# Two of four weight-block sums per Strassen unit, made by ScalarE copies and accumulating transfers of GpSimd

## The edit

The sums that go to slots 3 and 4 are made in two steps: ScalarE copies a block into the slot (for index 4 with its sign turned), and GpSimd issues a transfer from SBUF to SBUF that adds a second block to it. The sum for slot 2 is now formed from slot 4 instead of slot 3. The order of the operands on ScalarE becomes 3, 4, 2, 5, and VectorE's remaining two sums move behind the low half of index 3.

```diff
+            for u in range(PLAIN, UNITS):
+                npair = pairs_of(u)
+                pool.wait_ge(w_copied, nth(2, u, 1))
+                pool.dma_start(wr_raw[3][:, 0:npair], w_block(u, 2, 2, npair), accum_op=ALU.add).then_inc(w3_added, 16)
+                pool.wait_ge(w_copied, nth(2, u, 2))
+                pool.dma_start(wr_raw[4][:, 0:npair], w_block(u, 1, 1, npair), accum_op=ALU.add).then_inc(w4_added, 16)
...
+            def w_copy(u, idx):
+
+                npair = pairs_of(u)
+                wait_w_pair(act, u, 2)
+                act.wait_ge(prod, slot_free(u, idx))
+                act.activation(wr_raw[idx][:, 0:npair], w_block(u, 2, 1, npair), ACT.Copy, scale=1.0 if idx == 3 else -1.0
+                               ).then_inc(w_copied, 1)
...
                 act.wait_ge(g_set, gated(k, 1))
+                w_copy(u + 1, 3)
                 silu(0)
-                w_op_hi(u + 1, 3)
-                w_op_hi(u + 1, 2)
-                w_op_hi(u + 1, 4)
+                w_copy(u + 1, 4)
                 act.wait_ge(g_set, gated(k, 2))
                 silu(2)
-                w_op_hi(u + 1, 5)
+                w_op_hi(u + 1, 3)
+                w_op_hi(u + 1, 4)
                 act.wait_ge(g_set, gated(k, 3))
                 silu(1)
+                w_op_hi(u + 1, 2)
+                w_op_hi(u + 1, 5)
                 w_op_hi(u + 1, 6)
...
-                for idx in (0, 1, 3, 2) if last_of_chunk(u) else (0, 1, 3, 2, 4, 5, 6):
+                for idx in (0, 1, 3, 4, 2) if last_of_chunk(u) else (0, 1, 3, 4, 2, 5, 6):
                     if w < DOWN_UNITS - 1:
+                        if idx == 3:
+                            w_copy(u + 1, 3)
+                            w_copy(u + 1, 4)
                         w_op_hi(u + 1, idx)
-                    if last_of_chunk(u) and idx > 0:
+                    if last_of_chunk(u) and idx in (1, 2, 3):
                         h_part_hi(u + 1, {1: 0, 3: 1, 2: 2}[idx])
...
                 if n == 1:
-                    dve.wait_ge(prod, slot_free(u, 3))
-                    dve.tensor_tensor(wr_raw[3][:, m], w_block(u, 2, 1, npair), w_block(u, 2, 2, npair), ALU.add
+                    dve.wait_ge(w4_added, 16 * (u - PLAIN + 1))
+                    dve.wait_ge(prod, slot_free(u, 2))
+                    dve.tensor_tensor(wr_raw[2][:, m], w_block(u, 2, 2, npair), wr_raw[4][:, m], ALU.subtract
                                       ).then_inc(s_sum, 1)
-                elif n == 2:
...
-                elif n == 3:
-                    dve.wait_ge(prod, slot_free(u, 4))
-                    dve.tensor_tensor(wr_raw[4][:, m], w_block(u, 1, 1, npair), w_block(u, 2, 1, npair),
-                                      ALU.subtract).then_inc(s_sum, 1)
...
                 w_op_lo(u + 1, 1)
-                w_sum(u + 1, 1)
-                w_sum(u + 1, 2)
-                w_op_lo(u + 1, 3)
                 second_sum(u, 4, sr[:, 2, :])
-                w_sum(u + 1, 3)
                 gate_scaled(u, 2, 2)
                 silu_scaled(k, 1, 0)
+                second_sum(u, 5, sr[:, 1, :])
+                w_op_lo(u + 1, 3)
+                w_sum(u + 1, 1)
                 w_op_lo(u + 1, 4)
-                second_sum(u, 5, sr[:, 1, :])
-                w_sum(u + 1, 4)
                 gate_scaled(u, 3, 1)
+                w_sum(u + 1, 2)
                 w_op_lo(u + 1, 2)
```

More of the change, by code:

```diff
@@ L91, in hybrid_trunk @@
 def hybrid_trunk(nc, a, o):
-    HI_AT = (1, 2, 4, 3, 5, 6, 7)
+    HI_AT = (1, 2, 5, 3, 4, 6, 7)
+    LO_IN_CHANGE = (1, 2, 4, 3, 5, 6, 7)
     LO_AT = (1, 2, 5, 3, 4, 6, 7)
@@ L142, in lo_at @@
         if u >= UP_UNITS and (u - UP_UNITS) % NQ < 2:
-            return HI_AT[idx]
+            return LO_IN_CHANGE[idx]
         return LO_AT[idx]
@@ L422, in hybrid_trunk @@
         mask_set = sem("mask_set")
-        reset_set = sem("reset_set")
         own_set = sem("own_set")
@@ L471, in hybrid_trunk @@
         gm_full = sem("gm_full")
+        w_copied = sem("w_copied")
+        w3_added = sem("w3_added")
+        w4_added = sem("w4_added")
         gm_set = sem("gm_set")
@@ L780, in _ @@
                                pattern=[[-1, P]], channel_multiplier=1).then_inc(ones_set, 1)
-            pool.memset(reset[:], 1.0).then_inc(reset_set, 1)
-            pool.wait_ge(reset_set, 1)
+            pool.memset(reset[:], 1.0).then_inc(ones_set, 1)
+            pool.wait_ge(ones_set, 5)
             pool.memset(reset[:].rearrange("p (b n) -> p b n", n=DEC)[:, 0:R // DEC:L // DEC, 0:1], 0.0
-                        ).then_inc(reset_set, 1)
+                        ).then_inc(ones_set, 1)
+            for u in range(PLAIN, UNITS):
[4 more added lines that the diff above has]
+                pool.dma_start(wr_raw[4][:, 0:npair], w_block(u, 1, 1, npair), accum_op=ALU.add).then_inc(w4_added, 16)
             pool.wait_ge(mix_in, MIX_IN)
-            pool.wait_ge(reset_set, 2)
+            pool.wait_ge(ones_set, 6)
             pool.wait_ge(own_set, 1)
@@ L824, in w_op_hi @@
                 else:
-                    act.wait_ge(s_sum, nth(4, u, {3: 1, 2: 2, 4: 3, 5: 4}[idx]))
+                    if idx == 3:
+                        act.wait_ge(w3_added, 16 * (u - PLAIN + 1))
+                    elif idx == 4:
+                        act.wait_ge(w4_added, 16 * (u - PLAIN + 1))
+                    else:
+                        act.wait_ge(s_sum, nth(2, u, {2: 1, 5: 2}[idx]))
                     src = wr_raw[idx][:, 0:npair]
@@ L929, in down @@
                     h_part_hi(u, 3)
-                    w_op_hi(u, 4)
                     h_part_hi(u, 4)
@@ L1054, in _ @@
             act.wait_ge(prod, PLAIN_PRODUCTS * 2 + 6)
+            w_copy(3, 3)
+            w_copy(3, 4)
             act.wait_ge(t4_raw, KP)
@@ L1058, in _ @@
             w_op_hi(3, 3)
+            w_op_hi(3, 4)
             w_op_hi(3, 2)
@@ L1062, in _ @@
                 silu(q)
-            w_op_hi(3, 4)
             w_op_hi(3, 5)
@@ L1272, in w_op_lo @@
                 else:
-                    if idx in (2, 3):
-                        dve.wait_ge(s_sum, nth(4, u, 4 if idx == 2 else 2))
+                    if idx in (2, 4):
+                        dve.wait_ge(s_sum, nth(2, u, 2 if idx == 2 else 1))
                     src = wr_raw[idx][:, m]
@@ L1283, in w_sum @@
                 if n == 1:
-                    dve.wait_ge(prod, slot_free(u, 3))
-                    dve.tensor_tensor(wr_raw[3][:, m], w_block(u, 2, 1, npair), w_block(u, 2, 2, npair), ALU.add
+                    dve.wait_ge(w4_added, 16 * (u - PLAIN + 1))
+                    dve.wait_ge(prod, slot_free(u, 2))
+                    dve.tensor_tensor(wr_raw[2][:, m], w_block(u, 2, 2, npair), wr_raw[4][:, m], ALU.subtract
                                       ).then_inc(s_sum, 1)
-                elif n == 2:
[L1288 to L1291, removed]
-                elif n == 3:
-                    dve.wait_ge(prod, slot_free(u, 4))
-                    dve.tensor_tensor(wr_raw[4][:, m], w_block(u, 1, 1, npair), w_block(u, 2, 1, npair),
-                                      ALU.subtract).then_inc(s_sum, 1)
                 else:
                     dve.wait_ge(prod, slot_free(u, 5))
-                    dve.wait_ge(s_sum, nth(4, u, 2))
+                    dve.wait_ge(s_sum, nth(2, u, 1))
                     dve.tensor_tensor(wr_raw[5][:, m], w_block(u, 1, 2, npair), wr_raw[2][:, m], ALU.subtract
@@ L1387, in up @@
                     silu_scaled(k, 4, 3)
+                second_sum(u, 4, hq[:, 5, :])
+                h_product(u, k, 2, 5, 2)
+                second_sum(u, 5, hq[:, 3, :])
+                w_op_lo(u + 1, 3)
                 w_sum(u + 1, 1)
+                w_op_lo(u + 1, 4)
+                h_product(u, k, 3, 3, 1)
                 w_sum(u + 1, 2)
[L1390 to L1397, removed]
                 w_op_lo(u + 1, 2)
@@ L1495, in down_second @@
                 w_op_lo(u + 1, 1)
+                add_product(u, 4)
+                add_product(u, 5)
+                w_op_lo(u + 1, 3)
                 w_sum(u + 1, 1)
+                w_op_lo(u + 1, 4)
                 w_sum(u + 1, 2)
[L1498 to L1503, removed]
                 w_op_lo(u + 1, 2)
@@ L1581, in down @@
                     if not last:
[L1582 to L1587, removed]
+                        if idx in (0, 1, 6):
                             w_op_lo(u + 1, idx)
                         if idx == 5:
+                            w_op_lo(u + 1, 3)
+                            w_sum(u + 1, 1)
+                            w_op_lo(u + 1, 4)
+                            w_sum(u + 1, 2)
                             w_op_lo(u + 1, 2)
@@ L1692, in _ @@
             silu_scaled(1, 2, 1)
-            w_sum(3, 1)
-            w_sum(3, 2)
             for half in range(2):
@@ L1702, in _ @@
             plain_gate(2)
-            w_sum(3, 3)
-            w_sum(3, 4)
+            w_sum(3, 1)
+            w_op_lo(3, 4)
```

(4 more changed lines are left out.)

## The program it belongs to

```python
x = x + 0.5 * swiglu(rms_norm(x, n_f1), wg1, wu1, wd1)     # silu(x @ wg) * (x @ wu) @ wd
h = rms_norm(x, n_mix) @ w_in
...                                                         # mixers, second feed-forward block, embedding gate
```

## The kernel as it stood

| | |
|---|---|
| fastest run | 986.0 us |
| profiled execution | 987.51 us, span 985.8 us |
| spans of the cores | 977.4 to 985.8 us |
| PE busy | 957.1 us, 97% |
| DVE busy | 746.1 us, 76% |
| ACT busy | 445.4 us, 45% |
| POOL busy | 3.7 us |
| PE busy in each 50 us from 110 to 410 us | 50.00 us |
| PE busy in 410:460, 460:510, 510:560, 560:610, 610:660 us | 49.77, 46.94, 48.08, 50.00, 47.74 us |
| DMA share in 410:460 us | 0.71 |
| one weight addition on DVE (lines 1285, 1290, 1294, 1299) | 665 to 675 ns, 31 of each |
| one high half on ACT (line 828) | 613 to 617 ns |

### Profiler output for the unedited kernel

How to read it: one execution, slowest core, us unless ns; L and a number is a source line. 1 busy time by engine, 2 the same in 40 slices (tenths; PEclk the granted TensorE clock), 3 DMA queues, 4 the chain that set the end, 5 groups by cost and what they waited for, 6 DMA issues and landing times. The chain is left out here.

```text
span 985.8 us, 13094 instructions; the slowest of 8 cores (977.4 to 985.8 us)
## 1 busy us (share of the span) xinstructions
PE 957.1 (97%) x4998; PEld 815.5 (83%) x4998; DVE 746.1 (76%) x1095; ACT 445.4 (45%) x637; POOL 3.7 (0%) x19
## 2 busy tenths in 40 slices
PE   7999999999999999999999999999999989999997
PEld 6778888888888888887787788777788988999997
DVE  3879776776677677779768777889723887999885
ACT  4844333333334334255226224356323356756655
POOL 0000000000000000000000000000000000000000
PEclk9999999999999999999999999999899989999999
DMA  8304317314314314357529208224221548988880
GB/s 216 125 3 160 118 62 227 118 43 160 118 44 160 95 66 126 99 185 252 203 73 311 85 33 251 69 63 140 84 64 43 172 141 189 298 277 275 276 284 33
DMA packets 39070, 141.52 MB, mean 144 GB/s; under 512 B 4896, under 2 KB 6880, under 8 KB 33504
## 3 DMA queue, kind: packets, MB, share of 16 engines
q1 hardware_dynamic: 38864, 140.66, 45.6%
q10 hardware_dynamic: 144, 0.03, 0.0%
HBM read 119.64 MB, written 21.03 MB: 143 GB/s over the span
## 5 line engine op out<-in xcount | busy, mean ns | idle before, releaser
L2091 PE MATMUL ps<-op_hi,wr_hi 128*128 128x512 f32 x840 | 329.6, 392 | 8.1 <-DVE wr_lo L1276 4.0
L2091 PE MATMUL ps<-op_lo,wr_hi 128*128 128x512 f32 x840 | 327.6, 390 | 0.0
L2091 PE MATMUL ps<-op_hi,wr_lo 128*128 128x512 f32 x840 | 327.5, 390 | 0.0
L2091 PEld LDWEIGHTS ps<-op_hi,wr_hi 128*128 128x128 f32 x840 | 158.0, 188 | 48.0 <-DVE x L1432 9.7
L2091 PEld LDWEIGHTS ps<-op_hi,wr_lo 128*128 128x128 f32 x840 | 158.1, 188 | 33.2
L2091 PEld LDWEIGHTS ps<-op_lo,wr_hi 128*128 128x128 f32 x840 | 158.1, 188 | 32.5
L828 ACT ACTIVATE wr_hi<-wr_raw 128x512 fp32r<-128x512 f32 (+1 forms) x124 | 75.9, 617 | 163.4 <-DVE wr_raw L1285 64.5
L2181 PE MATMUL ps<-xhl,wh 128*128 128x268 f32 (+2 forms) x336 | 85.0, 343 | 4.1 <-DVE xhl L1935 1.8
L1276 DVE TENSOR_TENSOR wr_lo<-wr_raw,wr_hi 128x512 fp32r<-128x512 f32 (+1 forms) x124 | 80.9, 670 | 8.6 <-ACT wr_hi L828 4.0
L1432 DVE SCALAR_TENSOR_TENSOR x<-ps,x 128x512 f32<-128x512 f32 x84 | 57.3, 686 | 37.6 <-PE ps L2091 37.6
L1526 DVE TENSOR_TENSOR wl<-wst,wh 128x1024 fp32r<-128x1024 f32 (+1 forms) x64 | 75.5, 1197 | 9.5 <-ACT wh L922 9.5
(11 more groups left out here) (278 smaller groups left out, 1397.3 us busy)
## 6 DMA issues: line engine op xcount, KB each, us to landing
wst<-w_units SPq DMA_DIRECT2D x100, 512.0 KB, 5.2
h_ops<-hq SPq DMA_DIRECT2D x11, 1792.0 KB, 8.3
op_raw<-h_ops SPq DMA_DIRECT2D x14, 1024.0 KB, 9.1
wpair<-w_up SPq DMA_DIRECT2D x11, 1024.0 KB, 4.9
wpair<-w_gate SPq DMA_DIRECT2D x10, 1024.0 KB, 10.5
wpair<-w_down SPq DMA_DIRECT2D x8, 1024.0 KB, 6.6
op_raw<-h_ops SPq DMA_DIRECT2D x7, 768.0 KB, 6.2
x<-x_slots SPq DMA_DIRECT2D x5, 1024.0 KB, 10.3
```

The source lines that it names most:

```text
L2091: last = pe.matmul(out, w_[idx][:, m, :], x_[:, n, :], start=idx in (0, 1, 3) and m == 0 and w_ is wr_hi and x_ is xh_, stop=m == npair - ...
```

## A guess before measuring

The prediction took TensorE to bound the kernel where the change acts, with no stall in the steady units and 1 us lost net at each of three chunk changes: 986 + 3 = 989 us, range 980 to 1020 us.

## On the chip

Change in run time: +8.2%.

The kernel became slower: 1065.86 us in the profiled execution, and the ratio to the kernel before is 1.0816 (95% interval 1.0794 to 1.0838). The forecast was 989 us, 980 to 1020 us.

What follows compares the result with a forecast made beforehand.

Steps and rivals of the forecast that it cites:

- The bound on a gain: TensorE's waits, all at the changes of h chunk: taking work from VectorE gives back at most 7.1 us, 0.7%.
- The slack of a transfer: Between product 4 freeing its slot and the next unit's product 2: transfer fits up to 5.9 us (gate), 6.7 us (up).
- I estimate X at 4 to 5 us: no stall in the steady units.: Steady units: an accumulating 256 KB transfer takes 4 to 5 us, judged from plain loads, so TensorE does not stall.
- The strongest way to slower: Gate and some up units: accumulating form takes about 8 us, stalls 42 us, ends at 1028 us; slower by over 2%: 0.29.
- The chunk changes: Three chunk changes: transfers meet reloads of h and ScalarE's in-order wait delays high halves; 1 us lost each, net.

## Review

### Why the prediction was wrong

A unit here is one block product of seven products; its weight sums stand in slots, and slot n is free for the next unit when product n is done. Gate and up units alternate; the down units follow, in three chunks. At a chunk change the right operands, made from h, are loaded anew.

- **Main cause.** Two sums per unit became transfers that land late, and ScalarE and VectorE, each working in order, wait for them with the work behind them that TensorE needs. With the transfers left out and the copies and the new order kept, the kernel took 1000.4 us instead of 1066 us: 66 of the 80 us hang on the transfers, 14 us on copies and order.

- **The bound on a gain was never reached.** The prediction said that TensorE, busy throughout in the gate and up units, could win back at most 7.1 us. Even without the transfers the kernel was 14 us slower.

- **The slack of a transfer came out 0.9 us too large, for one wait left out.** The prediction worked out that a transfer may take at most 5.9 us in a gate unit, counting to the low half of block 2. That half was ready about when the sum says: at 309.0 us in a gate unit that the trace has at 290 to 312 us, with a transfer of 8.07 us. But TensorE waited until 309.8 us for ScalarE's copy of a product out of PSUM, which stood behind the high halves of blocks 2, 5 and 6 and was not in the sum. So some 5.0 us were free: a second landing of 6.0, 7.1 and 8.1 us was followed by a stall of 1.0, 2.1 and 3.1 us, and the 4.2 us of most up units by none.

- **The step that failed: "I estimate X at 4 to 5 us: no stall in the steady units."** X is the time from issue to landing of one transfer. It was 4.2 us for a transfer that is alone, so the size was good. But in every gate unit the transfers are issued while the 1792 KB store of h and the 1024 KB load of the next gate weights are on the same DMA engines, and there they landed in 5 to 9 us, and in up to 13.9 us beside the reload of x. The gate units lost 22.1 us of idle time. The trace of before had it: the store and the load went out together at 336.7 and 337.1 us, the load landed 11.0 us later, at 348.1 us, and product 3, whose slot is the first to be copied into, ended near 335.4 + 3 x 2.72 = 343.5 us. The prediction looked for such meetings only at the chunk changes. With an eighth of the h traffic the transfers' median landing was 4.2 us, the gate and up units idled 5.4 us, and the ratio fell from 1.082 to 1.039 (1.035 by the two fastest runs), so half of the loss or a little more came from transfers meeting h traffic (the kernel before, which idles 8.1 us in its down units, would have saved a part of these at most).

- **The same step failed in the down units, for a transfer alone.** The prediction took all 62 transfers as 256 KB in units like those it had looked at. The last chunk's products are 9 matmuls long, not 12, and there transfers of 192 KB that landed in 3.7 us were followed by 2.2 us of idle time, with much h traffic or little. With transfers that only copy, landing in 2.5 us, it was 1.0 us, and without transfers 0.7 us. In all the down units lost 8.4 us outside the chunk changes, 3.9 us of it in the first chunk behind a landing of 8.1 us.

- **Why so slow in company.** The packets of a transfer are not slowed; they start late. In the gate unit at 290 to 312 us none of them ran in the 5.4 us after issue, while SyncE's queue was at work, and then both transfers ran one after the other. In the packet records of all these gate units the first packet ran 3.8 to 5.7 us after issue (6.2 us beside the reload of x), and 1.85 us after it where the transfer was alone. The Trainium skill, in "DMA: Bandwidth & Descriptors", section "Queues, rings and completion order", says that an engine goes round its queues and changes at packet boundaries. Turns of single packets, as the profile counts them, are not what this trace shows: from 294.6 to 300 us 125 packets of SyncE's queue ran and none of the new one, and from 301.75 to 304.5 us 833 of the new one and one of SyncE's. Why SyncE's went first stays open.

- **What the packets cost.** An adding transfer of 256 KB went in 512 packets of 512 bytes: 31712 packets in all, 62 transfers with their completions. Plain ones of the same shape took 4832 in all, and adding ones whose source rows are 2 KB long 8928. By the share of their queue (12.4%, 4.6% and 8.4% of the span, over 31 units) the two transfers of a unit keep the DMA engines for 4.3, 1.5 and 2.9 us, as an estimate, and in the gate unit at 290 to 312 us that time came after SyncE's. The gate and up units idled 22.1 us with short rows and 5.9 us with plain transfers; with long rows it was 7.1 and 11.2 us on two cores that had idled 20.9 and 22.1 us. So fewer packets take away about half of these stalls or more, with the adding kept. What the adding itself costs beside the packets is not shown.

- **The strongest way to slower had the right size and a wrong condition.** It supposed that the adding form takes about 8 us everywhere and stalls gate and up units alike, by 42 us in all, up to 1028 us. It took 5 to 9 us, and only in company; the gate units stalled and the up units did not. The measured time is 38 us above that, by what follows.

- **The chunk changes were undersized by far.** The prediction had 1 us each, 3 us in all. At the changes TensorE idles 28.7 us instead of 6.7 us. Three things add up there. Copies and order alone bring it to 12.9 us, without any transfer. Transfers with little h traffic bring it to 19.4 us, since a high half of h stands behind the sum of slot 2, which stands behind the transfer. The reload of h, with transfers that took over 10 us to land at the first change, makes the rest. With two h halves moved ahead of these waits it was 20.2 us, on a core that had 29.3 us after the change.

- **Two terms were missing.** The first block-product unit, where ScalarE's copies stand ahead of the halves of x, lost 9.5 us, 4.3 us of it without any transfer. And stalls cost clock: after 3.1 us of idle time the granted clock was 0.50 for some 3 us, which is 1.2 GHz in place of 2.4, and over the run TensorE's busy time rose by 18.7 us.

- **What stays open.** How much of the loss at the chunk changes would go with long rows and the moved h halves together was not tried.

### What to carry to other kernels

Before work moves into a transfer, lay its start beside the other transfers that are on the DMA engines at that moment, in every kind of unit, and not only in the median landing time. Work out its slack in the shortest kind of unit too. Count its packets: in company their time came behind that of the other queue. And an engine that works in order should reach its wait for a transfer only after everything that doesn't need it, here the copies out of PSUM and the halves of h.

### What the runs showed that was not expected

An adding transfer is not cut into packets like a plain one. Alone, 256 KB within SBUF landed 2.7 us after issue when copied, 3.3 us when added from rows of 2 KB, and 4.2 us when added from rows of 512 bytes. GpSimd was busy 751 ns to issue a plain one and 1282 ns to issue the adding one. The Trainium skill's fit in "DMA: Bandwidth & Descriptors", section "Anatomy of one DMA — SWDGE (gpsimd) path", 2.0 us plus bytes at 436 GB/s, would give 2.6 us as an estimate; the plain transfers agree with it, and the adding ones, at 4.2 us, do not.
